# A padded low-rank table, later state loads and a reordered opening in a hybrid decoder layer

**Profile.** The page is one execution under the profiler, slowest core; times in us unless marked ns, Lnnn a source line. Parts: engine busy times, 40 slices in busy tenths (PEclk is TensorE's granted clock), DMA queues, the critical chain, the costliest instruction groups (busy, mean ns, idle before and its releaser), DMA issues.

```text
span 987.7 us, 23985 instructions
## 1 busy us (share of the span) xinstructions
PE 949.8 (96%) x10276; PEld 711.0 (72%) x10276; DVE 613.0 (62%) x1051; ACT 431.9 (44%) x833; POOL 362.8 (37%) x456
## 2 busy tenths in 40 slices
PE   3999889999999999999999999999999999999997
PEld 2777767865887668866887668856877668856783
DVE  4888886627844587527853587527844587347654
ACT  6775544533543335433543335523543335424323
POOL 0443641166303660077203760076203760067300
PEclk9997999999999999999999999999999999999999
DMA  7930431001130013001130013001130013001101
GB/s 246 360 119 3 143 125 54 19 1 44 37 94 1 17 50 73 37 1 44 40 90 2 23 44 88 22 1 44 55 76 1 23 44 82 6 1 44 66 7 43
DMA packets 41518, 56.04 MB, mean 57 GB/s; under 512 B 27794, under 2 KB 28604, under 8 KB 41404
## 3 DMA queue, kind: packets, MB, share of 16 engines
q1 hardware_dynamic: 41411, 54.51, 17.6%
HBM read 38.44 MB, written 9.86 MB: 49 GB/s over the span
## 4 chain that ended last, share of the span: by engine, by line
PE 67%; DVE 17%; ACT 8%; issue 3%; DMA 2%; POOL 1%; SPq 1%; DVEq 0%; ACTq 0%; POOLq 0%
PE pj L870 32%; PE op L1157 16%; PE pj L889 8%; DVE A L2191 3%; PE sc L960 2%; DVE xres L2084 2%; ACT xres L1498 1%; DVE w_lo L2056 1%; PE sc L1177 1%; PE op L1177 1%; DMA wo_hi<-in_w_units 1%; DVE X L2365 1%; PE m L1069 1%; ACT w_hi L1469 1%; PE pj L922 1%
## 5 line engine op out<-in xcount | busy, mean ns | idle before, releaser
L870 PE MATMUL pj<-h,w_hi 128*128 128x256 f16 (+1 forms) x3456 | 384.4, 265 | 3.2 <-DVE w_lo L2062 1.7
L870 PEld LDWEIGHTS pj<-h,w_hi 128*128 128x128 f16 x3456 | 310.1, 99 | 54.3 <-issue 12.8
L870 PE MATMUL pj<-h,w_lo 128*128 128x256 f16 (+1 forms) x1728 | 208.9, 264 | 0.0
L870 PEld LDWEIGHTS pj<-h,w_lo 128*128 128x128 f16 x1728 | 158.0, 99 | 17.4
L2191 DVE COPY_PREDICATED A<-cu8w,sc 64x384 f32<-64x384 uint8 (+1 forms) x168 | 74.1, 441 | 34.6 <-PE sc L960 31.3
L711 POOL TENSOR_TENSOR G<-B 128x256 f32<-128x256 f32 x17 | 12.7, 745 | 176.8 <-DVE B L2117 153.9
L2181 DVE COPY A<-sc 64x256 f32<-64x256 f32 x28 | 11.8, 421 | 86.5 <-PE sc L960 86.3
L889 PE MATMUL pj<-w_hi,h 128*128 128x512 f16 (+1 forms) x272 | 63.3, 379 | 1.4 <-DVE Q L2149 1.4
L2409 DVE SCALAR_TENSOR_TENSOR X<-X 128x512 f32<-128x512 f32 x32 | 22.1, 692 | 49.8 <-ACT X L1449 45.4
L1157 PE MATMUL op<-wo_hi,m_hi 128*128 128x512 f16 x224 | 53.0, 379 | 0.0
L1157 PE MATMUL op<-wo_hi,m_lo 128*128 128x512 f16 x224 | 52.9, 379 | 0.0
(11 more groups left out here) (355 smaller groups left out, 1657.1 us busy)
## 6 DMA issues: line engine op xcount, KB each, us to landing
xin<-in_x_prompt SPq DMA_DIRECT2D x16, 512.0 KB, 4.3
wo_hi<-in_w_units SPq DMA_DIRECT2D x16, 512.0 KB, 6.7
xres<-in_x_prompt SPq DMA_DIRECT2D x15, 512.0 KB, 3.6
out_y_prompt<-xres SPq DMA_DIRECT2D x14, 512.0 KB, 2.6
wo_lo<-in_w_units SPq DMA_DIRECT2D x12, 512.0 KB, 9.2
xres<-in_w_out SPq DMA_DIRECT2D x8, 256.0 KB, 3.4
gpost<-in_w_out SPq DMA_DIRECT2D x8, 256.0 KB, 2.9
m_hi<-in_x_prompt SPq DMA_DIRECT2D x1, 512.0 KB, 5.1
```

The lines of the kernel that those rows point to most:

```text
L870: m = pe.matmul(b[:, j * T:(j + 1) * T], w[:, k, col + 128 * j:col + 128 * j + 128], h[:, k, :], start=(n == 0 and k == 0), stop=(n == 2 a ...
```

**Starting point.**

- time, median of 3 runs: 991.25 us (990.15 to 994.35)
- profiled execution: time, span: 989.52 us, 987.7 us
- TensorE busy: 949.8 us (96%)
- VectorE, ScalarE, GpSimd busy: 613.0, 431.9, 362.8 us
- TensorE busy in 0 to 10, 10 to 20, 20 to 30 us: 1.10, 3.41, 7.70 us
- TensorE busy in 160 to 180, 180 to 200 us: 20.00, 20.00 us
- loads issued up to unit 2: meta and sample tokens; constants; low-rank weights; two token blocks; a2; u8 constants; units 0 to 2: 64 + 128; 159.5; 64; 2 x 512; 97; 135; 3 x 512 KB

**Computes.**

```python
h = _rmsnorm(x, norm_pre[l])
c = _split_cols(h @ w_in[l])        # 14 groups of 256 columns, and 16 low-rank columns
log_a = log_sigmoid(c['a_lr'] @ gla_w_a2[l] + gla_b_a[l]) / 16.0
o_a, s_gla = _chunked_gated_linear(q_a, k_a, v_a, log_a, s_gla)      # A
o_b = c['b_b'] * dwconv3(c['b_c'] * c['b_v']) * silu(c['b_z'])       # B
o_c, s_hgrn = _chunked_gated_linear(q_c, k_c, v_c, log_f, s_hgrn)    # C
o_d = pooled(c['d_v']) @ pool_w * pool_scale * silu(c['d_z'])        # D
x = x + _rmsnorm(concat(o_a, o_b, o_c, o_d) @ w_out[l], norm_post[l])
```

**Change tried.**

`a2` gets 112 rows, of which the last 15 are zero; the products still read 97 (the table is filled on the host). SyncE issues units 8 to 15 before the two states and the pooling weights, no longer after them. In the opening the lists of TensorE, ScalarE, VectorE and GpSimd, and the order in which the two projection banks are filled, are written anew; the operations are the same. The diff, cut to its core:

```diff
+LRPAD = 16 * (LRP // 16 + 1)
@@ fill_order
-        (0, "lr"), (0, "la"), (0, "a_q"), (0, "a_k"), (1, "lr"), ...
+        (0, "lr"), (0, "la"), (0, "a_k"), (0, "a_q"), (1, "lr"), ...
@@ tiles
-        a2 = sb("a2", [LRP + 1, GW])
+        a2 = sb("a2", [LRPAD, GW])
@@ SyncE
             for u in range(4, NSTAGE):
                 unit(u)
+            for u in range(NSTAGE, 2 * NSTAGE):
+                unit(u)
             sp.wait_ge(*at("xt", 1, 4))
             for br, name in enumerate(("state_gla", "state_hgrn")):
                 sp.dma_start(SS[br], ...)
             sp.dma_start(pw[:, :, :], a["c_pw"]).then_inc(once["pw"], 16)
-            for u in range(NSTAGE, NU):
+            for u in range(2 * NSTAGE, NU):
                 unit(u)
@@ TensorE
-                m = pe.matmul(..., a2[:, 128 * j:128 * j + 128], ...)
+                m = pe.matmul(..., a2[0:LRP + 1, 128 * j:128 * j + 128], ...)
...
             transpose_x(0, 0)
+            transpose_x(1, 0)
             low_rank(0)
-            transpose_x(1, 0)
             log_alpha(0)
+            proj(0, "a_k")
+            transpose_x(1, 1)
             proj(0, "a_q")
-            transpose_x(1, 1)
-            proj(0, "a_k")
...
             values_proj(0, 0)
-            transpose_keys(0, 0)
             proj(0, "c_q")
             proj(1, "c_f", (0,))
             proj(1, "c_f", (1,))
-            attend(0, 0)
+            transpose_keys(0, 0)
             proj(1, "c_q", (0,))
             proj(1, "c_q", (1,))
+            attend(0, 0)
+            updates(0, 0)
             proj(0, "d_v")
-            updates(0, 0)
...
@@ ScalarE
+            upper(7)
             alpha_log(1)
-            upper(7)
+            level_exp(0, 0, LAST)
             upper(8)
             upper(9)
-            a_query(1)
-            level_exp(0, 0, LAST)
             upper(10)
-            decays(0, 0)
             upper(11)
             upper(12)
+            a_query(1)
+            upper(13)
+            key_decays(0, 0)
+            upper(14)
             a_key(1)
-            upper(13)
+            upper(15)
             forget_log(0)
-            upper(14)
-            upper(15)
-            key_decays(0, 0)
...
@@ VectorE
             x_scale(0, 0)
+            x_scale(1, 0)
             x_lo(0, 0)
-            x_scale(1, 0)
...
             forget_in(0)
-            query_decay(0, 0)
             lower(13)
             forget_sum(0)
...
@@ host
-    add("a2", np.ascontiguousarray(np.concatenate([rank] * (2 * LRG) + [np.asarray(inputs["gla_b_a"])])))
+    rows = np.concatenate([rank] * (2 * LRG) + [np.asarray(inputs["gla_b_a"])])
+    add("a2", np.concatenate([rows, np.zeros((LRPAD - rows.shape[0], GW), np.float32)]))
```

More of the change, by code:

```diff
@@ L70, in fill_order @@
     fills = [
-        (0, "lr"), (0, "la"), (0, "a_q"), (0, "a_k"), (1, "lr"), (1, "la"), (1, "a_q"), (1, "a_k"),
+        (0, "lr"), (0, "la"), (0, "a_k"), (0, "a_q"), (1, "lr"), (1, "la"), (1, "a_q"), (1, "a_k"),
         (0, "c_f"), (0, "tin"), (0, "vi0"), (0, "c_q"), (1, "c_f"), (1, "c_q"), (0, "d_v"), (1, "vi0"),
-        (0, "d_z"), (1, "vi1"), (0, "po"), (0, "a_z"), (0, "c_z"), (0, "b_v"), (0, "b_c"), (0, "b_z"),
+        (0, "d_z"), (1, "vi1"), (0, "po"), (0, "a_z"), (0, "c_z"), (0, "b_c"), (0, "b_v"), (0, "b_z"),
         (0, "tails"), (0, "b_b"), (1, "d_v"), (1, "d_z"), (1, "po"), (1, "a_z"), (1, "b_c"), (1, "b_v"),
@@ L769, in _ @@
             pool.memset(lrb[LRP:LRP + 1, :], 1.0).then_inc(*give1(pool, "zero"))
+            exponents(0, 0, LAST)
             key_exponents(0, 0)
-            exponents(0, 0, LAST)
             factors(0, 0, LAST)
-            exponents(1, 0, 0)
-            key_product(0, 0)
             key_exponents(0, 1)
@@ L777, in _ @@
             exponents(0, 1, LAST)
+            key_product(0, 0)
+            exponents(1, 0, 0)
+            factors(0, 1, LAST)
             exponents(1, 0, 1)
-            factors(0, 1, LAST)
-            exponents(1, 0, 2)
+            key_product(0, 1)
             factors(1, 0, 0)
             factors(1, 0, 1)
-            key_product(0, 1)
+            exponents(1, 0, 2)
             exponents(1, 0, 3)
-            exponents(1, 0, 4)
             factors(1, 0, 2)
             factors(1, 0, 3)
+            exponents(1, 0, 4)
             factors(1, 0, 4)
@@ L793, in _ @@
             key_product(1, 0)
+            exponents(1, 1, 2)
             factors(1, 1, 0)
             factors(1, 1, 1)
-            exponents(1, 1, 2)
             exponents(1, 1, 3)
+            exponents(1, 1, 4)
             factors(1, 1, 2)
-            exponents(1, 1, 4)
             factors(1, 1, 3)
             factors(1, 1, 4)
-            key_exponents(1, 1)
             exponents(1, 1, LAST)
             factors(1, 1, LAST)
+            key_exponents(1, 1)
             key_product(1, 1)
@@ L921, in log_alpha @@
             for j in range(2):
-                m = pe.matmul(b[:, j * T:(j + 1) * T], a2[:, 128 * j:128 * j + 128], lrb[:, 0:T], start=True, stop=True)
+                m = pe.matmul(b[:, j * T:(j + 1) * T], a2[0:LRP + 1, 128 * j:128 * j + 128], lrb[:, 0:T], start=True, stop=True)
             m.then_inc(s["pj"], 1)
@@ L1247, in _ @@
             proj(1, "c_f", (1,))
-            attend(0, 0)
+            transpose_keys(0, 0)
             proj(1, "c_q", (0,))
             proj(1, "c_q", (1,))
+            attend(0, 0)
+            updates(0, 0)
             proj(0, "d_v")
-            updates(0, 0)
             values_proj(1, 0, (0,))
             values_proj(1, 0, (1,))
+            proj(0, "d_z")
+            values_proj(1, 1, (0,))
             recall(0, 0)
             scores(0, 1, LAST)
-            values_proj(1, 1, (0,))
-            proj(0, "d_z")
             values_proj(1, 1, (1,))
+            scores(1, 0, 0)
             pool_product(0)
-            scores(1, 0, 0)
             head_sums(0, 0)
-            transpose_keys(0, 1)
             proj(0, "a_z")
             sample_updates(0)
+            transpose_keys(0, 1)
+            proj(0, "c_z")
             attend(0, 1)
+            recall(0, 1)
             updates(0, 1)
-            recall(0, 1)
-            proj(0, "c_z")
             scores(1, 0, 1)
+            proj(0, "b_c")
+            sample_updates(1)
             head_sums(0, 1)
-            sample_updates(1)
+            scores(1, 0, 2)
             proj(0, "b_v")
-            scores(1, 0, 2)
-            proj(0, "b_c")
+            proj(0, "b_z")
             sample_updates(2)
             scores(1, 0, 3)
-            proj(0, "b_z")
+            scores(1, 0, 4)
             tails_out(0)
-            scores(1, 0, 4)
             sample_updates(3)
@@ L1283, in _ @@
             scores(1, 0, LAST)
+            proj(1, "d_v", (0,))
+            proj(1, "d_v", (1,))
             proj(1, "d_z", (0,))
-            proj(1, "d_v", (0,))
+            scores(1, 1, 0)
+            attend(1, 0)
             transpose_keys(1, 0)
-            proj(1, "d_v", (1,))
             updates(1, 0)
-            scores(1, 1, 0)
             proj(1, "d_z", (1,))
-            attend(1, 0)
             pool_product(1)
@@ L1294, in _ @@
             scores(1, 1, 1)
-            proj(1, "b_c", (0,))
-            scores(1, 1, 2)
             recall(1, 0)
             proj(1, "a_z", (1,))
+            scores(1, 1, 2)
+            proj(1, "b_c", (0,))
+            scores(1, 1, 3)
             proj(1, "b_c", (1,))
-            scores(1, 1, 3)
             head_sums(1, 0)
@@ L1304, in _ @@
             out_product(0, 0, 1)
+            scores(1, 1, LAST)
+            proj(1, "b_b", (0,))
             proj(1, "b_v", (0,))
+            transpose_x(2, 0)
+            transpose_keys(1, 1)
             proj(1, "b_v", (1,))
-            transpose_x(2, 0)
-            proj(1, "b_b", (0,))
-            scores(1, 1, LAST)
             proj(1, "b_b", (1,))
@@ L1314, in _ @@
             low_rank(2)
-            transpose_keys(1, 1)
+            attend(1, 1)
             log_alpha(2)
             updates(1, 1)
-            attend(1, 1)
             proj(1, "c_z", (0,))
@@ L1794, in _ @@
             x_hi(1, 0)
+            low_rank_out(0)
             upper(2)
-            low_rank_out(0)
             upper(3)
@@ L1800, in _ @@
             alpha_log(0)
+            x_hi(1, 1)
+            a_key(0)
             a_query(0)
-            x_hi(1, 1)
             upper(5)
-            a_key(0)
             low_rank_out(1)
             upper(6)
+            upper(7)
             alpha_log(1)
-            upper(7)
+            level_exp(0, 0, LAST)
             upper(8)
             upper(9)
-            a_query(1)
-            level_exp(0, 0, LAST)
             upper(10)
-            decays(0, 0)
             upper(11)
             upper(12)
+            a_query(1)
+            upper(13)
+            key_decays(0, 0)
+            upper(14)
             a_key(1)
-            upper(13)
+            upper(15)
             forget_log(0)
-            upper(14)
-            upper(15)
```

(158 more changed lines are left out.)

**Estimate beforehand.** Behind about 160 us TensorE is never idle, so only the opening's waste, TensorE's idle time and low-clock stretches, can go: 991.2 - 4 (head start) - 2.5 (new order and clock) = 984.7 us, range 978.5 to 990.5.

**After the run.** Change in run time: -1.1%.

The changed kernel takes 980.54 us (median of 4 runs, 979.53 to 981.75), the kernel before 990.77 us beside it; the ratio is 0.9893, 95% interval 0.9870 to 0.9916. That is 10.2 us less, where 6.5 were forecast. The profiled execution took 980.61 us, with a span of 978.8 us.

A forecast was written before the change was run, and what follows sets the result against it.

The forecast's parts named there:

- 97 rows were a backlog which every later weight unit waited for: Opening: the 97-row table holds up part of the transfer engines; with 112 rows the first projection starts 3.5 to 4 us earlier.
- the head start reaches the end: The opening moves forward as a whole while weights arrive, and the end gets it; counted as 4 us.
- the early units keep the weights arriving: Loading weight units 8 to 15 ahead of the 1 MB of states keeps weights arriving; no size of its own.
- the new order, with the clock, regains 2.5 us: The reordered lists regain part of TensorE's idle time in 120 to 130 us and of the low clock; 2.5 us together, less sure.
- one wait, 2.9 us in 120 to 130 us: TensorE idles 2.9 us in 120 to 130 us, of which the new order can regain part.
- bound by VectorE's stream: Opening: VectorE is 96% busy converting weights in 40 to 50 us, TensorE 89%; such an opening moves forward as a whole.
- part of the clock's 0.63 in 90 to 100 us would be regained: The new order can regain part of what the granted clock of 0.63 costs in 90 to 100 us; within the 2.5 us.

**Why the prediction was right in its sign and short by a third.**

The prediction was 984.7 us, with a range from 978.5 to 990.5, and 980.54 us lies in it; its sum of 6.5 us was too small by 3.7.

**The main cause.** The gain is two gains that add up: about 3.5 us from the table's row count, and 5 us or more from the new order of the four lists. The moved loads of the states gave nothing. In profiled spans, the kernel before took 987.7 us; with the table of 112 rows alone 983.8; the change with 97 rows 982.0; the whole change 978.8. These 8.9 us are 1.3 less than the 10.2 between the medians, since the profiled execution of the kernel before, 989.52 us, is faster than its median of 990.77. Taken over all runs, the ratios put the table at 3.5 to 4.0 us and the order at 7.5 to 8.7.

**That 97 rows were a backlog which every later weight unit waited for: right.** With 112 rows and nothing else changed, the issue behind the table fell from 3.13 to 0.60 us and the first projection started at 17.94 us, not at 21.59; with the new order and 97 rows the issue took 3.41 us again and the projection started at 22.14. The rate of the transfers in the first 17 us was nearly the same before and after the change (112, 361, 373, 343 against 111, 353, 381, 365 GB/s), so it was how the bytes were shared out that was at fault, not how many moved.

The packets in the two traces show how: with 97 rows, packets of 1 KB, a row each, start one after another, about 0.042 us apart, from 9.88 us on, and only 57 have started by 12.52 us; with 112 rows all 112 start between 9.59 and 11.16 us, many at once. Of the 128 rows of the u8 constants behind them, 120 start by 11.44 us with the 97-row table, and the last eight only from 15.01 us on; with 112 rows all have started by 11.54. So a part of what came later stood behind the table's rows, as the prediction had it, and by the pace, one row at a time, that part was one engine's. (Units 2 and 3 are also issued 2.4 us later with 97 rows, at 8.12 and not 5.76 us; the runs do not part this from the backlog.) The Trainium skill has the rule: "DMA: Bandwidth & Descriptors", section "Why a DMA increments its semaphore by 16 and not by 1", lets a transfer use the largest number of engines up to 16 that divides its slowest dimension, which is 1 for 97 rows and 16 for 112, and the packets of both traces agree. The same page of the Trainium skill, section "Specifications", gives about 27 GiB/s for an engine; 97 KB would by that keep one engine busy for 3.4 us, an estimate. By the trace's 0.042 us a row it would be 4.1 us, an estimate too; measured, the first projection started 3.34 to 3.89 us earlier with 112 rows than with 97.

**That the head start reaches the end: right.** Forecast 4 us, measured 3.9 us in the span of the kernel with the table alone (ratio 0.9960, 0.9934 to 0.9986), and 3.8 us when the table was made 97 rows again in the changed kernel (984.35 against 980.54). With the table alone the opening moved forward as a whole: the first projection came 3.65 us earlier, the first product with the output weights 3.31. Behind the opening TensorE had hardly any idle time to swallow it (20.00 us busy in 160 to 180 and again in 180 to 200 us, before and after).

**That the early units keep the weights arriving: not needed.** With the states loaded first again, the changed kernel took 980.66 us. The transfers then stand nearly still for about 4 us at 20 us, and the time is the same: the unit behind the early ones is issued at 32.0 to 32.3 us either way.

**That the new order, with the clock, regains 2.5 us: the term that was too small.** It was worth 5.0 to 5.7 us of span, and 7.5 to 8.7 us by the ratios over all runs. The sum looked at one wait, 2.9 us in 120 to 130 us, and at the clock in 90 to 100. The trace shows two places. In 20 to 80 us, part of which the prediction took as bound by VectorE's stream, TensorE's idle time fell from 5.0 to 1.1 us (table and early units in the old order, against the changed kernel), with VectorE busy for 52.6 and 52.5 of the 60 us: the work of VectorE was the same and left it 7 us idle, so its stream alone did not bound that stretch. That the gain comes from where the lists now meet is our reading; no run moves a single operation. In 100 to 140 us it fell from 5.3 to 2.2 us. Putting the old lists back on one side of about 100 us costs 4.9 us if it is the earlier side (985.40 us) and 4.5 if it is the later one (985.04), so both sides carry it; their shares can't be told apart within the intervals (3.1 us for the later side and 5.3 for the earlier by the ratios).

**That part of the clock's 0.63 in 90 to 100 us would be regained: wrong.** There it is 0.67, but 0.53 and 0.61 in the windows on either side, against 0.86 and 0.83 before. Only the dip behind the wait for the pooling went, in 120 to 130 us (0.83 to 1.00). Summed as (1 - clock) x 10 us over 80 to 130 us, what the clock withheld rose from 8.5 to 11.9 us, so the gain came in spite of the clock, from idle time of TensorE. When the wait for the pooling was filled with products that nothing reads, in the kernel with the old lists behind 100 us, the dip went as well, and the work behind it took 3.58 us where it had taken 6.48. The Trainium skill, "TensorE: Matmul & The Clock Gate", Part 1, has it that "the default state is throttled, and activity releases the throttle"; this run agrees, in that the clock stayed at 1.00 where the wait was filled. But of the 2.55 us won at the first output product the end kept only 0.4 us in the median and 1.0 in the span, so the dip alone isn't the price of the old order.

**What stays open:** which moves within the lists bring the order's gain, and why, with the wait filled, the waits for the transposing transfers in later steps grew by 1.6 us.

**What to carry to other kernels.**

Give a load a row count that the transfer engines can share out evenly, above all when it stands ahead of large loads that somebody waits for: 97 rows to 112 was worth 3.9 us here, and the sign to look for is an issue that takes 3 us where its neighbours take 0.45, with the total rate unchanged. Take a head start for real where the engine that sets the end has its idle time in front and hardly any behind. Size a reordering by the idle time of that engine summed over all stretches it touches, not by its largest wait. Part of what is won early can be given back at a later wait: it was so with the filled wait (1.6 of 2.55 us), and not with the table (3.65 us at the first projection, 3.9 at the end).

**What the hardware showed that was not expected.**

A load of 97 rows kept its rows on one engine, 1 KB every 0.042 us, and the last eight of the 128 rows of the load behind it started 3.6 us after the others, while the rate of all transfers together stayed what it was.

A wait of 3.07 us on TensorE cost about as much again behind it: at the granted clock of 0.50 in 120 to 125 us, the 2.4 GHz engine's lower level of 1.2, four float32 products took 2.05 us and sixteen float16 products 3.62, against 1.03 and 1.91 when the wait was filled. Here are those windows, open and then filled:

```profile
120.00:125.00 5.00, 4.46 (x17) 3.21 (x18) 4.69 (x10) 2.26 (x4) 0.00 (x0) 0.50 0.46 153
125.00:130.00 5.00, 5.00 (x67) 4.09 (x66) 2.17 (x4) 2.52 (x4) 2.17 (x3) 0.87 0.17 60
```

```profile
120.00:125.00 5.00, 5.00 (x70) 4.25 (x68) 4.23 (x9) 2.89 (x5) 0.00 (x0) 1.00 0.60 188
125.00:130.00 5.00, 3.93 (x75) 3.19 (x68) 4.58 (x8) 1.98 (x4) 4.73 (x6) 1.00 0.32 83
```

One kernel's time also moves with the clock that each execution is granted: the old lists up to 100 us with the new ones behind took 983.35 us at a mean clock of 0.992 and 989.86 us at 0.981. Its kept trace (989.13 us at 0.982) shows the clock at 0.50 without a break from 85 to 110 us. The spread goes with the lists ahead of 100 us: the four kernels that have the old ones there spread by 6.5 to 9.1 us in batches of 9 to 19 runs (the kernel before by 4.2 us in the four of the result), the five with the new ones by 1.3 to 3.5 us in 4 to 8 runs. So part of what the new order gains over all runs may be a steadier clock; with so few runs of some kernels this is not shown.
